# Routing per token tile from unscaled sums, interleaved with the out-projection of a hybrid mixer and mixture-of-experts step

### What is the reference?

```python
def rmsnorm(x, g):
    return x * lax.rsqrt(jnp.mean(x * x, axis=-1, keepdims=True) + 1e-6) * g
h = h + merged @ w_out                          # out-projection, end of token_mixer
t = rmsnorm(h, norm_ffn_g)                      # (320, 1024)
g_logits = t @ w_rg + b_rg                      # 4 groups
g_idx = argmax(g_logits); g_w = softmax(g_logits)[g_idx]
e_logits = (t @ w_re[g] + b_re)[g_idx]          # 8 experts of the chosen group
top_v, top_i = lax.top_k(e_logits, 2)
top_w = softmax(top_v) * g_w
for e in range(32):
    y = y + combine[:, e:e+1] * ((silu(t @ w_gate[e]) * (t @ w_up[e])) @ w_down[e])
h = h + y
```

### What was edited?

Four things. (1) The raw `h2`, not the normalized `hn`, is transposed and multiplied by the router weights; the gain goes once into the router weights (and again where the gathered tokens are copied), the row factor is applied to the 36 logits. ScalarE, not VectorE, scales `h2` to `hn`. (2) Each tile has its own routing, rank and slot steps, in the order 0, 2, 1, placed in between the out-projection and the first select, which is itself split by tile and by block. (3) The chain per tile is shorter: `max` and `max_index` find the two experts, the rank matmul adds the slot base, a masked sum writes the slot. (4) Overflow and weights (`overflow`, `spread`) are computed after the first select.

```diff
-    steps += mix(0) + mix(1) + ht(0) + mix(2) + [("logits", 0)] + ht(1) + [("logits", 1)] + ht(2) + [("logits", 2)]
-    steps += [("rank",)]
...
@@ TensorE @@
+            for c in range(2):
+                pe.wait_ge(full[SLOT[f"wo{c}"]], 16 * (TURN[f"wo{c}"] + 1))
+                mix(0, c, 2 + c, range(KD)).then_inc(S["mix_done"], 1)
+            for k in range(KD):
+                for c in range(2):
+                    last = mix(2, c, 4, [k])
+            last.then_inc(S["mix_done"], 1)
+            for h in range(2):
+                pe.wait_ge(S["h2_done"], h + 1)
+                flip(0, h, 5 + h, 0).then_inc(S["ht_ready"], 1)
+            mix(1, 0, 2, range(4))
+            pe.wait_ge(S["h2_done"], 4)
+            flip(2, 0, 7, 0)
+            flip(2, 1, 7, 4 * NS_TOK).then_inc(S["ht_ready"], 1)
...
+            logits(0, 4).then_inc(S["lg_ready"], 1)
+            mix(1, 0, 2, range(4, KD)).then_inc(S["mix_done"], 1)
...
+            logits(2, 7).then_inc(S["lg_ready"], 1)
+            mix(1, 1, 3, range(4))
...
+            rank(0, 0, [])
+            rank(2, NE, [0]).then_inc(S["rank_ready"], 1)
+            mix(1, 1, 3, range(4, KD)).then_inc(S["mix_done"], 1)
...
+            flip(1, 0, 5, 0).then_inc(S["ht_ready"], 1)
...
+            first_select(0, range(4))
...
+            flip(1, 1, 6, 0).then_inc(S["ht_ready"], 1)
+            first_select(0, range(4, 6))
...
+            logits(1, 4).then_inc(S["lg_ready"], 1)
+            first_select(0, range(6, KD))
...
+            first_select(2, range(4))
...
+            rank(1, 0, [0, 2]).then_inc(S["rank_ready"], 1)
+            first_select(2, range(4, KD))
...
+            first_select(1, range(KD)).then_inc(S["sel_done"], 1)
-            pe.wait_ge(S["pick_done"], 1)
-            select(P).then_inc(S["sel_done"], 1)
...
@@ VectorE: per tile, in place of one chain over all three @@
+            def route(i, b, turn):
...
+                STT(lg[0:n, i, :], ps[b][0:n, 0:NG + NE], rs[0:n, 1, i:i + 1], brt[0:n, :], ALU.mult, ALU.add).then_inc(
+                    S["lg_read"], 1)
...
+                link(RED(gm, gl, X, ALU.max))
+                link(STT(e4[0:n, i, :], gl, gm, rv4[0:n], ALU.is_equal, ALU.mult))
+                link(RED(m4, e4[0:n, i, :], X, ALU.max))
+                link(TS(pen[0:n, i, :], rv4[0:n], m4, -BIG, ALU.not_equal, ALU.mult))
...
+                link(v_.max(top[0:n, i, :], ml[0:n, i, :]))
+                link(v_.max_index(topi[0:n, i, :], top[0:n, i, :], ml[0:n, i, :]))
+                link(v_.tensor_copy(topf[0:n, i, :], topi[0:n, i, 0:2]))
+                TS(A[0:n, 0, i, :], iota32[0:n], topf[0:n, i, 0:1], None, ALU.is_equal)
+                link(TS(A[0:n, 1, i, :], iota32[0:n], topf[0:n, i, 1:2], None, ALU.is_equal))
+                TT(M[0:n, i, :], A[0:n, 0, i, :], A[0:n, 1, i, :], ALU.add).then_inc(S["mats"], 1)
+            def place(i, at):
...
+                link(STT(over[0:n, i, :], rk, -float(CAP), base32[0:n, :], ALU.add, ALU.is_ge))
+                link(STT(val[0:n, i, :], over[0:n, i, :], 65536.0, rk, ALU.mult, ALU.add))
+                for k in range(2):
+                    last = STT(fixk[0:n, i, :], A[0:n, k, i, :], 1.0, val[0:n, i, :], ALU.mult, ALU.mult,
+                               accum_out=slot[0:n, k, i:i + 1])
...
+            add_mix(1, 1, 3, 5)
+            dve.wait_ge(S["h2_done"], 6)
+            dve.sem_inc(used[SLOT["wo1"]], 1)
...
+            newton(1, P)
+            route(1, 4, 3)
+            dve.wait_ge(S["rank_ready"], 2)
+            place(1, 0)
+            first_pick(1)
...
             def copy_xT(width):
                 for b in range(2):
-                    last = v_.tensor_copy(xT[:, 4 * b:4 * b + 4, 0:width],
-                                          ps[b][:, :].rearrange("p (k s) -> p k s", k=4)[:, :, 0:width])
+                    last = TT(xT[:, 4 * b:4 * b + 4, 0:width], ps[b][:, :].rearrange("p (k s) -> p k s", k=4)[:, :, 0:width],
+                              bt(gp_[:, 4 * b:4 * b + 4], width), ALU.mult)
...
                 copy_xT(P).then_inc(S["xT_done"], 1)
+                if q == 0:
+                    spread()
                 if q + 1 < NQ:
                     build_pass(q + 1)
+                if q == 0:
+                    overflow()
```

More of the change, by code:

```diff
@@ L151, in banks @@
     for st in STEPS:
-        if st[0] in ("log", "exp", "decay", "st_out", "st_in", "hg_p", "gate") or st == ("mix", 2, 1):
+        if st[0] in ("log", "exp", "decay", "st_out", "st_in", "hg_p", "gate"):
             continue
@@ L166, in banks @@
             rotate(st, "main", 0, 2)
-    return where
-BANK = banks()
+    return where, taken
+BANK, TAKEN = banks()
 UNIT_LAST = {}
@@ L272, in mixer_moe @@
         lg = part(137, 3 * 36, "p (t e) -> p t e", t=3)
[L273 to L281, removed]
+        M = part(138, 3 * NE, "p (t e) -> p t e", t=3)
+        A = part(138.5, 6 * NE, "p (k t e) -> p k t e", k=2, t=3)
+        ml = part(139.25, 3 * NE, "p (t e) -> p t e", t=3)
+        over = part(139.75, 3 * NE, "p (t e) -> p t e", t=3)
+        val = part(140.25, 3 * NE, "p (t e) -> p t e", t=3)
+        e4 = part(140.75, 3 * NG, "p (t e) -> p t e", t=3)
+        pen = part(140.8125, 3 * NG, "p (t e) -> p t e", t=3)
+        gx = part(140.875, 3 * NG, "p (t e) -> p t e", t=3)
+        top = part(141, 3 * 8, "p (t e) -> p t e", t=3)
+        topi = part(141.125, 3 * 8, "p (t e) -> p t e", t=3).bitcast(U32)
+        topf = part(141.25, 3 * 2, "p (t e) -> p t e", t=3)
+        r1 = [part(141.3125 + 0.0625 * i, 3, "p (t e) -> p t e", t=3) for i in range(7)]
+        ovj = part(151, OV * NE, "p (j e) -> p j e", j=OV)
+        nE = part(153.5, NE)
+        ovt = part(153.75, NE)
+        incl = part(154, NE)
+        corr = part(154.25, NE)
+        nei = part(154.5, NE).bitcast(I32)
+        fix3 = part(154.75, 3 * NE, "p (t e) -> p t e", t=3)
+        fixk = part(155.25, 3 * NE, "p (t e) -> p t e", t=3)
+        fix = part(155.625, 6, "p (k t) -> p k t", k=2)
+        tiles = part(155.75, OV)
+        gp_ = part(158.375, KD)
+        base32 = part(158.5, NE)
         ident = sb("ident", [P, P])
@@ L641, in _ @@
                         is_filled(last, key)
[L642 to L689, removed]
@@ new lines, in _, with mix @@
+            wait_filled(pe, ("proj", "wa1", 3))
+            for s in (6, 7):
+                pe.sem_inc(used[s], 1)
+            for b in range(2, 8):
+                pe.wait_ge(emptied[b], TAKEN[b])
+            pe.wait_ge(S["merged_ok"], KD)
+            def mix(i, c, b, ks):
+                t0, n = TOK[i]
+                r = 0 if n == P else n * c
+                for k in ks:
+                    last = mm(ps[b][r:r + n, :], merged[:, k, t0:t0 + n], unit_view(f"wo{c}")[:, k, :],
+                              start=k == 0, stop=k == KD - 1)
+                return last
@@ new lines, in flip, with logits @@
+            def flip(i, h, b, at):
+                n = TOK[i][1]
+                for k in range(4):
+                    c = (4 * h + k) * P
+                    last = nc.tensor.transpose(ps[b][:, at + k * n:at + (k + 1) * n], h2[0:n, i, c:c + P], ident[0:n, 0:n])
+                return last
+            def logits(i, b):
+                t0, n = TOK[i]
+                for k in range(KD):
+                    last = mm(ps[b][0:n, 0:NG + NE], hnT[:, k, t0:t0 + n], wrt[:, k, :], start=k == 0, stop=k == KD - 1)
+                return last
@@ new lines, in rank, with first_select @@
+            def rank(i, at, earlier):
+                out = ps[7][:, at:at + NE]
+                mm(out, ones[0:1, :], base32[0:1, :], start=at == 0, stop=False, skip_group_check=True)
+                for j in earlier:
+                    mm(out, ones[:, :], M[:, j, :], start=False, stop=False, skip_group_check=True)
+                return mm(out, upper[:, :], M[:, i, :], start=False, stop=True, skip_group_check=True)
+            def first_select(i, ks):
+                t0, n = TOK[i]
+                for k in ks:
+                    last = mm(ps[k // 4][:, (k % 4) * P:(k % 4 + 1) * P], hn[0:n, i, k * P:(k + 1) * P], pick[0:n, i, :],
+                              start=i == 0 and k % 4 == 0, stop=i == 1, skip_group_check=True)
+                return last
@@ new lines, in _ @@
+            pe.wait_ge(S["mats"], 2)
+            rank(0, 0, [])
+            rank(2, NE, [0]).then_inc(S["rank_ready"], 1)
+            mix(1, 1, 3, range(4, KD)).then_inc(S["mix_done"], 1)
+            pe.wait_ge(S["h2_done"], 5)
+            flip(1, 0, 5, 0).then_inc(S["ht_ready"], 1)
+            for b in range(2):
+                pe.wait_ge(emptied[b], TAKEN[b])
+            pe.wait_ge(S["hn_done"], 1)
+            pe.wait_ge(S["pick_t"], 1)
+            first_select(0, range(4))
+            pe.wait_ge(S["h2_done"], 6)
@@ L691, in select @@
+            first_select(2, range(4, KD))
+            pe.wait_ge(S["lg_read"], 3)
+            for j in range(3):
```

(166 more changed lines are left out.)

248 lines of the change are left out of this document (86 added, 162 removed).

### What does the profiler show before the change?

How to read it: one execution, slowest core, us unless ns; L and a number is a source line. 1 busy time by engine, 2 the same in 40 slices (tenths; PEclk the granted TensorE clock), 3 DMA queues, 4 the chain that set the end, 5 groups by cost and what they waited for, 6 DMA issues and landing times.

```text
span 1108.6 us, 10610 instructions
## 1 busy us (share of the span) xinstructions
PE 871.1 (79%) x4044; PEld 457.0 (41%) x4044; DVE 392.1 (35%) x985; ACT 151.7 (14%) x241; POOL 165.5 (15%) x331
## 2 busy tenths in 40 slices
PE   4987999959999989999489676757669676765683
PEld 3653666436566656654344131313115131311331
DVE  3558876678857111104422121202112121101203
ACT  2120214431342210001100000000000000000101
POOL 1377755138312000000000000000000000000000
PEclk9988998969979999999559898989986998988777
DMA  9422322233132221665419999999999999999521
GB/s 272 162 76 76 112 79 69 93 114 116 29 114 95 76 101 56 196 255 227 201 48 411 409 409 409 409 409 409 409 409 409 410 409 409 409 409 409 199 102 47
DMA packets 100377, 262.27 MB, mean 237 GB/s; under 512 B 13308, under 2 KB 31336, under 8 KB 99944
## 3 DMA queue, kind: packets, MB, share of 16 engines
q1 hardware_dynamic: 84120, 253.55, 59.1%
q10 hardware_dynamic: 16208, 8.05, 2.6%
HBM read 255.42 MB, written 6.18 MB: 236 GB/s over the span
## 4 chain that ended last, share of the span: by engine, by line
PE 47%; SPq 34%; DMA 7%; DVE 7%; issue 3%; ACT 2%; POOL 0%; DVEq 0%; ACTq 0%; PEldq 0%
SPq L451 34%; PE bank L540 24%; DMA arena<-in_w_exp_down_dram 4%; PE bank L659 3%; PE bank L695 3%; DMA arena<-in_w_exp_up_dram 2%; PE bank L533 2%; PE bank L622 2%; PE bank L782 1%; PE bank L555 1%; PE bank L722 1%; PE bank L604 1%; PE bank L565 1%; PE bank L566 1%; PE bank L708 1%
## 5 line engine op out<-in xcount | busy, mean ns | idle before, releaser
L540 PE MATMUL bank<-arena 128*128 128x320 f32 x960 | 283.6, 455 | 7.1 <-DMA arena<-in_w_branch_a_dram 4.0
L722 PE MATMUL bank<-arena 128*32 128x512 f32 x1024 | 154.3, 736 | 112.9 <-DMA arena<-in_w_exp_gate_dram 63.2
L540 PEld LDWEIGHTS bank<-arena 128*128 128x128 f32 x960 | 189.5, 200 | 98.4 <-issue 27.5
L722 PEld LDWEIGHTS bank<-arena 128*32 128x32 f32 x1024 | 31.5, 121 | 222.3 <-DMA arena<-in_w_exp_gate_dram 75.9
L1630 DVE TENSOR_TENSOR arena<-bank,arena 128x512 f32<-128x512 f32 (+1 forms) x54 | 37.3, 690 | 239.7 <-PE bank L708 238.7
L695 PE MATMUL bank<-arena 128*128 128x128 f32 (+3 forms) x432 | 93.6, 355 | 11.5 <-DVE arena L1605 11.5
L695 PEld LDWEIGHTS bank<-arena 128*128 128x128 f32 (+1 forms) x432 | 73.2, 231 | 40.2 <-issue 23.2
L764 PE MATMUL bank<-arena 128*32 128x512 f32 x512 | 62.3, 626 | 24.8 <-DMA arena<-in_w_exp_down_dram 20.0
L1674 DVE TENSOR_TENSOR arena<-bank,arena 128x512 f32<-128x512 f32 x8 | 8.5, 1062 | 117.3 <-issue 102.9
L708 PE MATMUL bank<-arena 128*128 128x512 f32 (+1 forms) x108 | 42.4, 609 | 2.1 <-ACT arena L1064 1.1
L764 PEld LDWEIGHTS bank<-arena 128*32 128x32 f32 x512 | 15.2, 112 | 66.6 <-DMA arena<-in_w_exp_down_dram 29.4
(11 more groups left out here) (319 smaller groups left out, 923.7 us busy)
## 6 DMA issues: line engine op xcount, KB each, us to landing
arena<-in_w_exp_gate_dram SPq DMA_DIRECT2D x33, 2048.0 KB, 23.9
arena<-in_w_exp_up_dram SPq DMA_DIRECT2D x33, 2048.0 KB, 23.9
arena<-in_w_exp_down_dram SPq DMA_DIRECT2D x33, 2048.0 KB, 23.8
arena<-in_w_in_dram SPq DMA_DIRECT2D x13, 2048.0 KB, 8.6
out_hg_s_dram<-arena ACTq DMA_DIRECT2D x8, 512.0 KB, 3.2
arena<-in_w_glu_dram SPq DMA_DIRECT2D x2, 2048.0 KB, 7.8
arena<-in_w_branch_a_dram SPq DMA_DIRECT2D x2, 2048.0 KB, 8.7
arena<-in_w_out_dram SPq DMA_DIRECT2D x2, 2048.0 KB, 9.2
```

The lines of the kernel that those rows point to most:

```text
L540: last = mm(bank(st, NT), w[:, k, j * P:(j + 1) * P], act[:, k, :], start=k == 0, stop=k == kt - 1)
L722: last = mm(ps[b][e * CAP:(e + 1) * CAP, :], xT[:, k, e * CAP:(e + 1) * CAP], ring[s][:, 1024 * e + DE * kk_:1024 * e + DE * (kk_ + 1)], s ...
```

### What were the times without the change?

| what | value |
|---|---|
| median of 3 runs | 1110.62 us (1106.26 to 1113.39) |
| the profiled execution: its time, its span | 1110.34 us, 1108.6 us |
| PE (matmul) busy | 871.1 us, 79% |
| DVE (VectorE) busy | 392.1 us, 35% |
| ACT (ScalarE) busy | 151.7 us, 14% |
| DMA | 262.27 MB, mean 237 GB/s over the span |

### What did the forecast say?

It took the weight stream at 409 GB/s as the bound from the first expert pass on; gate matmuls starting at 546 to 551 us, 23 to 28 us earlier, shift everything behind, giving 1087 us, 8 times in 10 between 1081 and 1095.

### What happened to the run time?

Change in run time: -2.9%.

| | before | after |
|---|---|---|
| median | 1109.26 us (4 runs) | 1078.01 us (4 runs, 1075.12 to 1080.64) |
| ratio after / before | | 0.9711, 95% interval 0.9678 to 0.9744 |
| profiled execution, its time and span | 1110.34, 1108.6 us | 1080.64, 1078.9 us |
| PE busy | 871.1 us | 857.1 us |

What follows compares the result with a forecast made beforehand.

Steps and rivals of the forecast that it cites:

- The step that failed: Ahead of the first freed buffer: gate matmuls start 23 to 28 us earlier, and the end moves by as much.
- Its range for that start, 546 to 551 us: Start of the first gate matmuls behind select and copy, claimed 23 to 28 us earlier than before.
- its own terms: Up to the gate matmuls: out-projection to 529 us, logits 535, route 538, slots 541, select 2.8 or 5.0, copy 1.5 us.
- the end moves with the first gate matmuls: Weight stream: its first full buffer is freed by the gate matmuls, so the end moves by as much as they do.
- the out-projection would end at 529 us: Out-projection with two tiles' transposes, logits and ranks inside, about 6 us more TensorE work; before, it ended at 522.94 us.
- tile 1's logits and factor: Behind the out-projection, only tile 1 is left: add, transpose, logits and factor done by 535 us.
- Route, rank and slots 3 + 3 us: Tile 1's chain: route of some 12 short VectorE steps to 538 us, rank and slots to 541 us.
- The last third of the select: First select's rest behind tile 1's slots: 2.8 us at full clock or 5.0 us at half, two thirds done meanwhile.
- The forecast of 1087 us: Predicted time of the whole changed kernel, 8 times in 10 between 1081 and 1095 us.
- the ring's last three loads: Last three weight chunks of the first 8 buffers: asked for 6 us later, harmless since they land by about 547 us.
- weights and overflow bookkeeping fit under gate and up: Spread and overflow, put off behind the first select: some 7 us of VectorE under 16 us of gate and up.
- The rival: Half clock stays in the three passes, some 15 us more each, giving 1130 us; slower by over 1% had chance 0.02.

### Why the gain was larger than predicted

The main cause: TensorE no longer stands still while VectorE routes, and so it also keeps the full clock longer. Everything behind the first buffer that the gate matmuls free hangs on the weight loads, which run at 409 GB/s through the passes, and takes 531.3 us with and without the change. Ahead of it, from the first out-projection matmul to the load into that buffer, the profiled executions show 91.8 us before and 61.1 us after, 30.7 us less. Up to the first gate matmul TensorE idles 20.0 us less (23.1 to 3.0 us) and is busy 8.9 us less (65.0 to 56.1 us); the buffer is then free 1.7 us sooner behind that matmul (3.71 to 1.99 us).

The last two terms, 10.6 us, are close to what the clock is worth by itself: with the old kernel's pauses filled by idle matmuls and nothing else changed, the load came 10.2 us earlier, at a ratio of 0.990 (0.9869 to 0.9931). Before, TensorE paused from 525.8 us on, the granted clock was 0.74 of full in the 3 us up to 528 us and 0.50 (1.2 GHz) until the first gate matmuls, so that the first select took 15.0 us where it takes 8.5 us at 1.00. The Trainium skill, TensorE: Matmul & The Clock Gate, "What's actually happening", calls 1.2 GHz the idle state and says that activity releases it to 2.4 GHz; the filled pauses, with the select at 1.00, agree.

The step that failed is a size, not the mechanism, in three places. The prediction let the end move by exactly as much as the gate matmuls start earlier, and so put at nothing what the clock gives between that start and the first freed buffer: 1.7 us. Its range for that start, 546 to 551 us, is not what its own terms add up to: pick at 541 us, 2.8 to 5.0 us of select and 1.5 us of copy make 545.3 to 547.5 us, and the measured start is 545.6 us. And 1087 us, 23.6 us under the time before, stands for a start at 550.0 us, 2.5 to 4.7 us later than its terms gave, for no reason that it states.

Point by point:

- That the end moves with the first gate matmuls: right in the mechanism, 1.7 us short in the size. The matmuls start 28.0 us earlier in the traces, the load and the end 29.7 us.
- That the out-projection would end at 529 us, with 6 us more TensorE work inside it: it took 41.1 us from its first matmul, against 37.4 before, so 3.7 us more, and ended at 527.6 us though it began 0.9 us later than in the old trace. Over by 2.3 us. The work put inside took 5.9 us, as predicted; but the old 37.4 us already held the transposes of tile 0 and two short waits, 2.7 us (513.12 to 515.85 us), which the sum did not take out.
- That tile 1's logits and factor would be ready 6 us behind it, at 535 us: they were read at 532.3 us, 4.7 us behind it. This and the term above are together 3.6 us too much.
- Route, rank and slots 3 + 3 us: 2.8 + 3.7 us, with the pick at 538.8 us in place of 541.
- The last third of the select 2.8 us at full clock or 5.0 us at half: 3.8 us, at a granted clock of 0.50. So the clock was the slow one, and the price of it was too high: 48 records sorted by tile took 11.2 us at 0.50, a third of which is 3.7 us. Left out was that TensorE still had half of the 64-row tile and the count per expert to do, which put the start of this piece 1.6 us behind the pick.
- The start of the gate matmuls: against the middle of what the terms add up to, 546.4 us, it came 0.8 us earlier. That is luck in part: the errors above, 1.4 us (the out-projection's 2.3 us less the 0.9 us by which it began later) and 1.3 us too much, 0.5 us of route and slots and 1.6 us of leftover work too little, mostly cancel. Measured from the out-projection's start, the gate matmuls begin 28.9 us earlier.
- The forecast of 1087 us against the measured 1078.0 us, 9.0 us: 3.6 us because it stands above the middle of its own terms, 0.8 us for the terms, 1.7 us for the missing one between the gate matmuls and the load, and 2.9 us because the traces are of single executions: the changed kernel's is the slowest of its four, 2.6 us above their median, and the old one's is 0.3 us below the median that the forecast started from.
- That the ring's last three loads, asked for 5.3 us later (528.55 for 523.22 us), do no harm, and that weights and overflow bookkeeping fit under gate and up: right. The first gate matmul waited 1.46 us for VectorE's copy and for no load, VectorE had done the bookkeeping by 554.8 us, and the second select followed the gate and up matmuls without a wait, at 559.5 us.
- The rival, a clock that stays at half in the passes: it did not. The granted clock is 1.00 from 546 to 570 us and 0.92 from 560 to 670 us, as it was in the passes before (0.92).

What each part is worth when it alone is undone, by the time of that load: out-projection ahead of the routing on TensorE, 10.1 us later; the first select in one piece behind the last pick, 7.4 us; weights and overflow bookkeeping ahead of tile 1's pick, 5.9 us. They overlap, each with some of the clock in it, so they are no shares of a sum. That the length of tile 1's chain counts is supported by doing its route steps on VectorE twice: TensorE waited 2.5 us more for them, the gate matmuls moved by 2.5 us and the load by 4.0 us (one run). VectorE's way from the last logits to the pick fell from 17.2 to 6.5 us; beside the weights and the overflow bookkeeping put off, no run separates how much of that the new instructions (`max`, `max_index`, the masked sum) bring and how much the split by tile. The raw transposes, and the scaling moved to ScalarE, were not tried by themselves either.

### What carries over to other kernels?

Where a stream of loads waits for its first free buffer, look for the work between the last big matmul and that buffer, and price TensorE's pauses there twice: once as waiting, once as the slower clock of the matmuls behind them. Cut a serial chain by tiles so that its parts run under matmuls that are there anyway, keep some of those matmuls back for the last tile, and put what nobody needs yet (weights, overflow) behind the transfer that the next stage waits for. When parts are undone singly, compare stretches from one event of the trace to another: the starts of this stage differ by 5 us between traces, about as much as some of the parts are worth.

### What did the runs show of the hardware?

- The order of the select matters at half clock. The same 48 records of 128 columns, both times at a granted clock of 0.50, took 15.03 us with 128-row and 64-row weights in turn (15 changes) and 11.17 us sorted by tile (2 changes), 3.9 us less. In turn, the records of the three tiles also add into the same block of the result one right behind the other; sorted, they do not. At full clock the order in turn takes 8.5 us; sorted, pieces of 8 and 12 records took 1.06 and 1.78 us, 0.13 to 0.15 us each, which would be 6.4 to 7.1 us for 48, an estimate. Why was not isolated.
- The clock fell near short pauses, but not always. In the changed kernel TensorE waited 1.33 us up to 535.09 us, and the granted clock was 0.51 and 0.50 in the three stretches of 3 us from 534 to 543 us, where it was busy 1.9, 3.0 and 3.0 us. In the old kernel with 14, 17 and 20 filler matmuls in its pauses TensorE was busy nearly without a break from 537 us on, waited 1.4 us ahead of the gate matmuls, and the clock was 0.52 from 570 to 573 us; with 9, 9 and 12 fillers the same wait left it at 1.00. Whether it falls for a pause of this size is not settled.
- A float32 filler matmul of 128x320 with its weights loaded anew took 0.55 to 0.56 us at a granted clock of 1.00 (11.01 us for 20, 6.71 us for 12). It leaves two records of about 0.28 us each in the trace, so a price read from one record is half of the matmul's.
